# The output projection of a hybrid layer as seven block products per pair of token tiles

**Profile.** How to read it: one execution, slowest core, us unless ns; L and a number is a source line. 1 busy time by engine, 2 the same in 40 slices (tenths; PEclk the granted TensorE clock), 3 DMA queues, 4 the chain that set the end, 5 groups by cost and what they waited for, 6 DMA issues and landing times.

```text
span 1297.7 us, 19722 instructions
## 1 busy us (share of the span) xinstructions
PE 1256.8 (97%) x7886; PEld 1117.3 (86%) x7886; DVE 557.6 (43%) x1225; ACT 467.4 (36%) x1035; POOL 124.2 (10%) x222
## 2 busy tenths in 40 slices
PE   6999999999999999999989999999999999999997
PEld 5788889889779886888977799888999999999886
DVE  5663444556883233256763433321211123545411
ACT  5552324454673243346552344332222210212100
POOL 0000000000113000000011000000000000665111
PEclk9999999999999999999989999999999999999999
DMA  7432111110006330101221322355432324652222
GB/s 259 153 124 89 41 41 53 34 33 17 23 14 215 111 111 24 33 17 45 80 66 45 100 97 62 105 181 168 165 93 81 95 97 132 213 192 67 96 91 73
DMA packets 103757, 121.23 MB, mean 93 GB/s; under 512 B 10035, under 2 KB 75379, under 8 KB 103539
## 3 DMA queue, kind: packets, MB, share of 16 engines
q1 hardware_dynamic: 88962, 92.70, 22.9%
q0 software_dynamic: 4336, 13.90, 2.9%
q10 hardware_dynamic: 10368, 13.37, 2.9%
HBM read 92.69 MB, written 27.26 MB: 92 GB/s over the span
## 4 chain that ended last, share of the span: by engine, by line
PE 91%; DVE 4%; ACT 2%; issue 1%; DMA 1%; ACTq 0%; POOLq 0%; POOL 0%; DVEq 0%
PE heavy L972 16%; PE heavy L974 16%; PE heavy L973 16%; PE heavy L998 8%; PE heavy L1000 7%; PE heavy L999 7%; PE scores L1107 3%; PE attended L1132 2%; DMA arena<-x_prompt 1%; PE transposed L1121 1%; PE attended L1395 1%; PE scores L1377 1%; PE scores L1276 1%; PE transposed L1084 1%; PE heavy L1008 1%
## 5 line engine op out<-in xcount | busy, mean ns | idle before, releaser
L972 PE MATMUL heavy<-h_hi,rp_hi 128*128 128x364 f32 (+1 forms) x504 | 167.8, 333 | 0.0
L974 PE MATMUL heavy<-h_hi,rp_lo 128*128 128x364 f32 (+1 forms) x504 | 165.5, 328 | 0.0
L973 PE MATMUL heavy<-h_lo,rp_hi 128*128 128x364 f32 (+1 forms) x504 | 165.5, 328 | 0.0
L972 PE MATMUL heavy<-h_hi,rc_hi 128*128 128x364 f32 (+1 forms) x456 | 155.3, 340 | 0.0
L974 PE MATMUL heavy<-h_hi,rc_lo 128*128 128x364 f32 (+1 forms) x456 | 149.7, 328 | 0.0
L973 PE MATMUL heavy<-h_lo,rc_hi 128*128 128x364 f32 (+1 forms) x456 | 149.7, 328 | 0.0
L1545 ACT ACTIVATE arena<-heavy 128x364 f32<-128x364 f32 (+1 forms) x108 | 50.9, 471 | 246.9 <-PE heavy L974 241.6
L729 POOL TENSOR_TENSOR merged<-merged,arena 128x364 f32<-128x364 f32 (+1 forms) x48 | 59.7, 1244 | 401.6 <-DVE arena L2015 400.5
L972 PEld LDWEIGHTS heavy<-h_hi,rp_hi 128*128 128x128 f32 x504 | 94.8, 188 | 2.1 <-issue 2.0
L973 PEld LDWEIGHTS heavy<-h_lo,rp_hi 128*128 128x128 f32 x504 | 94.8, 188 | 0.0
L974 PEld LDWEIGHTS heavy<-h_hi,rp_lo 128*128 128x128 f32 x504 | 94.7, 188 | 0.0
(11 more groups left out here) (338 smaller groups left out, 2722.5 us busy)
## 6 DMA issues: line engine op xcount, KB each, us to landing
arena<-kept_tanh SPq DMA_DIRECT2D x24, 544.0 KB, 4.3
rp_whole<-w_in SPq DMA_DIRECT2D x21, 512.0 KB, 4.3
rc_whole<-w_in SPq DMA_DIRECT2D x19, 512.0 KB, 4.0
out<-arena POOLq DMA_DIRECT2D x36, 256.0 KB, 3.3
kept_tanh<-arena ACTq DMA_DIRECT2D x48, 182.0 KB, 1.9
ru_whole<-w_branch SPq DMA_DIRECT2D x24, 256.0 KB, 2.9
kept_tanh<-arena ACTq DMA_DIRECT2D x24, 180.0 KB, 4.2
arena<-x_prompt SPq DMA_DIRECT2D x8, 512.0 KB, 6.4
```

The lines of the kernel that those rows point to most:

```text
L972: nc.tensor.matmul(out, a_hi, b_hi, start=(x == 0), stop=False)
L973: nc.tensor.matmul(out, a_hi, b_lo, start=False, stop=False)
L974: end = nc.tensor.matmul(out, a_lo, b_hi, start=False, stop=(x == len(terms) - 1))
```

**Timings so far.**

| | before |
|---|---|
| median of 3 runs | 1299.15 us |
| range of the runs | 1298.14 to 1301.63 us |
| the profiled execution's own time | 1299.52 us |
| its span in the profile | 1297.7 us |
| TensorE (PE) busy | 1256.8 us, 97% |
| VectorE (DVE) busy | 557.6 us, 43% |
| ScalarE (ACT) busy | 467.4 us, 36% |
| GpSimd (POOL) busy | 124.2 us, 10% |
| chain that ended last: share on PE, on DVE | 91%, 4% |

**Reference program.**

```python
    ua = (oa.reshape(B, T, A_WIDTH) * jax.nn.silu(az)) @ w_branch[0]
...
    ub = (ob.reshape(B, T, G_WIDTH) * jax.nn.silu(gz)) @ w_branch[1]
...
    um = (om.reshape(B, T, M_WIDTH) * jax.nn.silu(mz)) @ w_branch[2]

    g_a, g_b, g_m = jnp.split(gl, N_BRANCH, axis=-1)
    merged = jax.nn.sigmoid(g_a) * ua + jax.nn.sigmoid(g_b) * ub + jax.nn.sigmoid(g_m) * um
    y = x + merged @ w_o
```

**Change tried.** The 1024 prompt rows are taken as four pairs of token tiles. With the two tiles of a pair as block rows, the 1024 features as two block columns of A (`merged`) and the two halves of `w_o`'s rows and columns as the blocks of B, the eight block products of a pair become seven, in Winograd's form of Strassen's scheme: A11·B11, A12·B21, and five products of sums, S2·T2, S3·T3, S1·T1, A22·T4 and S4·B22. A block product has 12 matmuls against 512 columns. T1 to T4 (the sums of blocks of `w_o`) are made by VectorE in eight pieces during U and split beside the first products of O; the whole second half of `w_o` is therefore loaded earlier. S1 to S4 are made by VectorE for each pair and split like any operand. The two plain products of all four pairs come first, then the sample rows, then the five others pair by pair. VectorE puts the quarters of y together from the banks, a running sum `u` in the place of A11, and four output rows' buffers in place of two. The jobs of the stage O leave the list. Some semaphores are merged, without other effect. The core of the diff:

```diff
-    add("O", [("out", r, 0) for r in range(PT + 1)] + [("out", r, 1) for r in (*range(PT - 1), PT, PT - 1)])
...
-          "o1": (35072, 26112)}
+          "o1": (35072, -512)}
...
+NPAIR = PT // 2
+OUTS = [(2 * p, 0) for p in range(NPAIR)] + [(PT, 0), (PT, 1)]
+OUTS += [t for p in range(NPAIR) for t in ((2 * p, 1), (2 * p + 1, 1), (2 * p + 1, 0))]
+T2, T3, T1, T4 = range(4)
+O0_BESIDE = {JOB_OF["up", 2, 3 + c // 2, 1 + c % 2]: c for c in range(4)}
+T_BESIDE = {JOB_OF["up", 1, 5 + x // 2, 1 + x % 2]: ((T1, T3)[x // 2], x % 2) for x in range(4)}
+T_BESIDE.update({JOB_OF["up", 2, 1 + x // 2, 1 + x % 2]: ((T2, T4)[x // 2], x % 2) for x in range(4)})
...
-        x_res, y_row = [at(39424 + 512 * i, [W]) for i in range(2)], [at(40448 + 512 * i, [W]) for i in range(2)]
+        x_res = [at(o, [W]) for o in (39424, 39936, 25600)]
+        y_row = [at(o, [W]) for o in (40448, 40960, 50432, 50944)]
+        TB = [trio(f"t{i}", 17408 + 2048 * i, o, [4, W]) for i, o in enumerate((26112, 5632, 3584, 28160))]
...
+        X_BANK, Y_BANK = [sc[:, p, :] for p in range(NPAIR)], [TR[:, :], OB[:, :], HV[0][:, :], HV[1][:, :]]
+        TURN = NPAIR + 2
+
+        def y_bank(i):
+            return Y_BANK[i % len(Y_BANK)]
...
+        def running_sum(p):
+            return merged_half(0, tile_cols(2 * p))
...
+        def o_block(x, y):
+            return [v[:, 4 * y:4 * y + 4, :] for v in W4[f"o{x}"]]
...
+            for k in [*range(TURN), *(TURN + 3 * p + x for p in range(NPAIR) for x in (1, 2, 0))]:
+                r, j = OUTS[k]
+                i = k % len(y_row)
+                pool.wait_ge(o_read, k + 1 if k < TURN else TURN + 5 * ((k - TURN) // 3) + (5, 3, 4)[(k - TURN) % 3])
+                pool.dma_start(dst[:, j * W:(j + 1) * W], y_row[i][0:ROWS_TILE(r), :]).then_inc(y_out[i], 16)
...
+                if u == KD - 2:
+                    load_set("o1", w_o[0, :, W:2 * W].rearrange("(k p) n -> p k n", p=P))
                 if u == KD + 3:
                     load_set("o0", w_o[0, :, 0:W].rearrange("(k p) n -> p k n", p=P))
-                if u == 2 * KD + 3:
-                    load_set("o1", w_o[0, :, W:2 * W].rearrange("(k p) n -> p k n", p=P))
...
+            def o_product(out, a, b):
+                (a_hi, a_lo), (b_hi, b_lo) = a, b
+                for k in range(4):
+                    nc.tensor.matmul(out, a_hi[:, k, :], b_hi[:, k, :], start=(k == 0), stop=False)
+                    nc.tensor.matmul(out, a_hi[:, k, :], b_lo[:, k, :], start=False, stop=False)
+                    end = nc.tensor.matmul(out, a_lo[:, k, :], b_hi[:, k, :], start=False, stop=(k == 3))
+                return end
+
+            for p in range(NPAIR):
+                pe.wait_ge(mt_split, p + 1)
+                if p >= 2:
+                    hv_wait_free(pe, STAGE["U"][-1])
+                    hv_wait_free(pe, STAGE["U"][-2])
+                pe.wait_ge(w4_split, 4 * SETS.index("o0") + 2)
+                o_product(X_BANK[p], OA[p % 2][0], o_block(0, 0)[:2])
+                pe.wait_ge(w4_split, 4 * SETS.index("o0") + 4)
+                o_product(Y_BANK[p], OA[p % 2][1], o_block(0, 1)[:2]).then_inc(o_prod, 1)
+            pe.wait_ge(mt_split, NPAIR + 1)
+            for x in range(2):
+                pe.wait_ge(o_read, x + 1)
+                w_hi, w_lo, _ = W4[f"o{x}"]
+                for k in range(KD):
+                    if x and k % 2 == 0:
+                        pe.wait_ge(w4_split, 4 * SETS.index("o1") + k // 2 + 1)
+                    nc.tensor.matmul(Y_BANK[x], o_sample[:, k, :], w_hi[:, k, :], start=(k == 0), stop=False)
+                    end = nc.tensor.matmul(Y_BANK[x], o_sample[:, k, :], w_lo[:, k, :], start=False, stop=(k == KD - 1))
+                end.then_inc(o_prod, 1)
+            for p in range(NPAIR):
+                s2, s3, s1, s4 = (v[:2] for v in OS[p % 2])
+                a22 = OA22[p % 2], h_lo[:, 4:8, tile_cols(2 * p + 1)]
+                products = ((s2, TB[T2], t_split, T2 + 1), (s3, TB[T3], t_split, T3 + 1), (s1, TB[T1], t_split, T1 + 1),
+                            (a22, TB[T4], t_split, T4 + 1), (s4, o_block(1, 1), w4_split, 4 * SETS.index("o1") + 4))
+                for x, (a, b, b_split, count) in enumerate(products):
+                    i = TURN + 5 * p + x
+                    pe.wait_ge(s_split, 5 * p + x + 1)
+                    pe.wait_ge(b_split, count)
+                    pe.wait_ge(o_read, i - len(Y_BANK) + 1)
+                    o_product(y_bank(i), a, b[:2]).then_inc(o_prod, 1)
...
+            def merged_high(p):
+                t = tile_cols(2 * p) if p < NPAIR else slice(NP_TOK, T)
+                act.wait_ge(madd_done, added_to(t.stop - 1))
+                if p == 0:
+                    hv_wait_full(act, last_up(3 * KD - 3))
+                elif p in (2, 3):
+                    act.wait_ge(o_prod, p - 1)
+                for x in range(2):
+                    hi = OA[p % 2][x][0] if p < NPAIR else o_sample[:, 4 * x:4 * x + 4, 0:NS_TOK]
+                    end = nc.scalar.copy(hi, merged_half(x, t))
+                end.then_inc(mt_high, 1)
+
+            def t_high_of(i):
+                hi, _, whole = TB[i]
+                for x in range(2):
+                    end = nc.scalar.copy(hi[:, 2 * x:2 * x + 2, :], whole[:, 2 * x:2 * x + 2, :])
+                end.then_inc(t_high, 1)
+
+            def pair_high(p, some):
+                act.wait_ge(s_made, p + 1)
+                s2, s3, s1, s4 = OS[p % 2]
+                for i in some:
+                    if i == 3:
+                        hi, whole = OA22[p % 2], merged_half(1, tile_cols(2 * p + 1))
+                    else:
+                        hi, _, whole = (s2, s3, s1, None, s4)[i]
+                    nc.scalar.copy(hi, whole).then_inc(s_high, 1)
+
+            def first_product(p):
+                act.wait_ge(o_prod, p + 1)
+                nc.scalar.copy(running_sum(p), X_BANK[p].rearrange("p (k t) -> p k t", k=4)).then_inc(u_ready, 1)
+
+            def sample_low_rows(x):
+                act.wait_ge(o_prod, NPAIR + x + 1)
+                act.wait_ge(o_read, NPAIR + x)
+                nc.scalar.copy(low_rows_out, Y_BANK[x][NS_TOK:P, :]).then_inc(low_rows, 1)
+
+            merged_high(0)
             hv_wait_full(act, STAGE["U"][-1])
-            act.wait_ge(w_set_in["o1"], 16)
-            for r in range(3, PT + 1):
-                merged_high(r)
-                if r in (3, 4, 5, 6):
-                    set_high("o1", r - 3)
-            for j in range(2):
-                n = job("out", PT, j)
-                hv_wait_full(act, n)
-                act.wait_ge(rows_added, sample_rows(n) - 1)
-                nc.scalar.copy(low_rows_of(n), HV[BANK[n]][NS_TOK:P, :]).then_inc(low_rows, 1)
+            merged_high(1)
+            hv_wait_free(act, STAGE["U"][-1])
+            hv_wait_free(act, STAGE["U"][-2])
+            t_high_of(T2)
+            merged_high(2)
+            t_high_of(T3)
+            for c in range(2):
+                set_high("o1", c)
+            merged_high(3)
+            for c in range(2, 4):
+                set_high("o1", c)
+            merged_high(NPAIR)
+            t_high_of(T1)
+            pair_high(0, (0, 1))
+            first_product(0)
+            sample_low_rows(0)
+            pair_high(0, (2,))
+            t_high_of(T4)
+            sample_low_rows(1)
+            pair_high(0, (3, 4))
+            for p in range(1, NPAIR):
+                pair_high(p, range(5))
+                first_product(p)
...
+            def t_made(i, x):
+                k = slice(2 * x, 2 * x + 2)
+                a, b = {T1: (o_block(1, 0)[2], o_block(0, 0)[2]), T3: (o_block(1, 1)[2], o_block(1, 0)[2]),
+                        T2: (o_block(1, 1)[2], TB[T1][2]), T4: (o_block(0, 1)[2], TB[T2][2])}[i]
+                if i == T1:
+                    dve.wait_ge(w_set_in["o1"], 16)
+                    dve.wait_ge(w_set_in["o0"], 16)
+                if i == T2:
+                    hv_wait_full(dve, job("up", 1, KD - 1, 2))
+                settle(nc.vector.tensor_tensor(out=TB[i][2][:, k, :], in0=a[:, k, :], in1=b[:, k, :], op=ALU.subtract))
+
+            def merged_low(p):
+                t = tile_cols(2 * p) if p < NPAIR else slice(NP_TOK, T)
+                dve.wait_ge(mt_high, p + 1)
                 for x in range(2):
-                    k = slice(4 * x, 4 * x + 4)
-                    if r == PT:
-                        low((h_hi[:, k, t], sample_low[:, k, :], merged_half(x, t)))
-                    end = low((h_hi[:, k, t], h_lo[:, k, t], merged_half(x, t)))
+                    hi, lo = OA[p % 2][x] if p < NPAIR else (o_sample[:, 4 * x:4 * x + 4, 0:NS_TOK],
+                                                             o_sample[:, 4 * x:4 * x + 4, NS_TOK:P])
+                    end = low((hi, lo, merged_half(x, t)))
                 end.then_inc(mt_split, 1)
 
             for n in [*STAGE["G"][1:], *STAGE["U"]]:
@@ -2517,17 +2622,112 @@
```

(214 more changed lines are left out.)

22 lines of the change are left out of this document (1 added, 21 removed).

**Outcome.** Run time went down by 0.63%.

The changed kernel takes 1290.73 us (median of 5 runs, 1287.72 to 1292.81) beside 1299.13 us (5 runs, 1298.14 to 1301.63): a ratio of 0.9937 with a 95% interval of 0.9925 to 0.995, 8.4 us faster. The forecast was 1290.7 us in a range of 1288.2 to 1295.5.

A forecast was written before the change was run, and what follows sets the result against it. TensorE was taken to bound the output projection: 1299.15 us, less 10.9 us for 48 saved matmuls, plus 2.5 us of waits at the seam, gave 1290.7 us, range 1288.2 to 1295.5.

The forecast's parts named there:

- 48 matmuls less: Output projection: one of eight block products saved in each of four pairs, 48 x 0.227 = 10.9 us off TensorE.
- The elementwise work of the pairs: Output projection, steady state: VectorE's 18 operations a pair take some 12 us, narrowly under 13.6 us of matmuls.
- The weights' sums in U: Up-projections: eight VectorE subtractions of about 1.2 us each fit where it is busy 29 of 60 us; counted as nothing.
- The price at the seam: Early output projection: TensorE waits about 2 us before pair 1, a few tenths before the first sums; 2.5 us added.
- The crowding ahead of pair 0's sums: First 30 us of the output projection: splitting, first sums and reading first banks coincide, a reason given for the 2.5 us.
- The other side: Output projection: 18 operations at 0.95 us make VectorE need 17 us a pair, about 1301 us; slower given 0.04.

**Why the prediction was right.**

**The main cause.** The kernel became faster because TensorE, which bounds the output projection, has 48 matmuls less to do there, at 0.227 us each: 10.9 us, of which 9.39 arrived in the stretch from the last gate multiplication to the last addition to y (94.30 us before, 84.91 us after). With those 48 matmuls put back as repeats, and everything else of the change kept, the stretch took 95.78 us and the kernel 1300.25 us, beside 1298.78 us for the kernel before in the same series. The missing 1.5 us are one wait of TensorE for VectorE, at the seam: where the first pair's five products of sums end and the second pair's begin. The pairs are counted from 0, so the second is pair 1.

**The elementwise work of the pairs stays under the matmuls: right.** The prediction counted 18 operations of VectorE a pair at about 12 us against 13.6 us of matmuls. A pair's loop measured 11.5 us and ended with VectorE waiting 1.67 us for TensorE. With one sum of pairs 1 to 3 made three times in place of once, 1.4 us of VectorE more a pair, no wait appeared after the seam; with it made nine times, 5.8 us more a pair, TensorE waited before each of these pairs. So the room is between these two. ScalarE, busy for 29.46 of 84.91 us, was never what TensorE waited for.

**The weights' sums in U cost nothing: right.** The up-projections took 141.39 us before and after, with 9.1 us more of VectorE's work in them.

**The price at the seam: right in place and in VectorE's order, too large, and in part wrong in its reasons.** The prediction had 2.5 us lost, about 2 before pair 1 and some tenths before the first sums. Its reasons were that splitting and reading crowd VectorE in the first 30 us, and that what pair 1 needs stands behind pair 0's late additions. Measured were 94.30 - 10.88 = 83.42 us against 84.91 us, 1.5 us, all before pair 1, where two matmuls started 1.58 us apart and the next two 0.33, in place of 0.23; the first sums came in time. Making two low parts of pair 1's sums ahead of two of pair 0's additions, with no work taken away, brought the stretch to 83.59 us: the operations weren't too many, they stood in the wrong order in a queue that runs in order. The crowding ahead of pair 0's sums had no part in it: with the 48 matmuls put back VectorE was idle there for 3.27 and 3.81 us, in place of 0.55 and 1.09, and the wait before pair 1 was still 1.17 us. The Trainium skill, in "TensorE: Matmul & The Clock Gate", section "Architectural detail: the array is 16× 32×32, not 1× 128×128", calls VectorE's queue strictly first in, first out; these traces agree, since the reordering alone removed the wait of 1.19 us.

**Two errors that cancelled.** That the forecast of 1290.7 us met 1290.73 us so closely is luck. The stretch gained 9.39 us, not the 8.4 that were summed, and the median fell by 8.4. The difference of 1 us is within what executions differ by ahead of U, where the profiled one of the changed kernel was 2.5 us later than that of before; the other executions have no trace, so this isn't shown for the median.

**The other side.** The prediction saw the kernel slower at about 1301 us if VectorE needed 17 us a pair. Made real with eight more operations for each of pairs 1 to 3, it was 1304.15 us in a single run. The mechanism holds: TensorE waited 12.5 us, where the prediction's sum had 13. The price was too low by a term that the sum doesn't have, since TensorE ran at half its clock after two of the three waits, which cost about 4.5 us by the distances between its matmuls (an estimate).

**What to carry to other kernels.**

A scheme that trades matmuls for additions pays by the saved matmuls' spacing on a bound TensorE, if the elementwise operations per group take less time than the group's remaining matmuls; count both per group (here 11.5 against 13.6 us). Leave some room, since a wait can bring the low clock on top of its own length. Then look at the start, where groups aren't yet staggered: in an in-order queue put whatever the next group's first matmul needs ahead of what only finishes the last one. Measure by a stretch of the trace that begins behind everything unchanged, since with executions that differ by 5 us a few runs' medians show a gain of 9 us to no better than a microsecond or two.

**What was not expected of the hardware.**

**A wait can cost twice.** After TensorE's wait of 1.19 us in the changed kernel the matmuls of 512 columns went on at 0.23 us and a granted clock of 1.00 (2.4 GHz). After the one of 2.58 us, with two operations of VectorE more a pair, the clock stood at 0.50 (1.2 GHz) and six of them started 0.42 to 0.60 us apart, 1.3 us lost on top of the wait. The same followed waits of 6.9 and 2.7 us with eight operations more, while one of 2.9 us in the same run was followed by a granted clock of 1.00 and the usual spacing. So the length of the wait alone doesn't tell. The Trainium skill ("TensorE: Matmul & The Clock Gate", section "Wait — 56ns, not 53.3ns?") gives 426.7 ns start to start for 512 columns at the low clock and 215.7 ns at the high one; the first agrees with the 0.43 us here, while the second is 5% under the 0.227 us here.

**The same code at another clock.** Between 250 and 270 us, far ahead of the change, the execution of before ran at 1.00 and the one of after at 0.91 (time, PE, weight loads, DVE, ACT, POOL busy with counts, clock, DMA):

```profile
250.00:270.00 20.00, 18.22 (x114) 16.13 (x113) 11.39 (x36) 9.38 (x29) 0.88 (x4) 1.00 0.10 27
570.00:600.00 30.00, 27.54 (x241) 24.22 (x241) 21.61 (x60) 16.75 (x52) 0.78 (x1) 0.94 0.10 27
```

```profile
250.00:270.00 20.00, 18.22 (x105) 16.13 (x104) 10.37 (x34) 9.14 (x28) 0.00 (x0) 0.91 0.10 27
570.00:600.00 30.00, 27.67 (x233) 24.48 (x232) 20.97 (x58) 15.70 (x48) 0.78 (x1) 0.89 0.10 28
```

TensorE is busy for 18.22 us in both first rows and does nine matmuls less in the second. Over the six profiles, the start of U goes with the number of places at which the clock fell. It was at 1053.0 us in the two executions that kept 1.00 at both places (with the repeated product and with eight more operations), at 1055.3 us in the two where it fell only in the second (the kernel before and the changed order on VectorE), and at 1057.2 and 1057.8 us in the two where it fell in both (two more operations, and the changed kernel). So each fall went with about 2 us, and the 2.5 us by which the changed kernel's profile is late ahead of U go with one fall more. What decides in an execution whether the clock falls there stays open.
